# Expert-layer norm of a two-layer trunk: squares summed beside the preceding projection, inverse root applied to logits and token rows

## The edit

The channel sums move out of `moe`. A new class `Squares` runs in the preceding projection: after each chunk's last residual add, ScalarE squares the chunk and VectorE adds the square to a running sum of 128 channels by 320 tokens. In `moe`, three small matmuls sum that over channels, with tokens on the output's partitions. ScalarE and VectorE each multiply half of the chunks by the gain alone, and the inverse root, now one number for each token on its partition, is applied to the logits (VectorE) and to the token rows as ScalarE copies them.

```diff
+class Squares:
+    def __init__(self, m, ctx):
+        self.m = m
+        self.total = view(m.arena, 20480, T)
+        self.sq = view(m.arena, 20480 + T, 2, T)
+        self.made, self.added = (ctx.enter_context(signal(m, n)) for n in ("squares_made", "squares_added"))
+
+    def square(self, act, c):
+        if c >= 3:
+            act.wait_ge(self.added, c - 2)
+        out = self.sq[:, c % 2, :] if c else self.total
+        act.activation(out, self.m.x[:, c, :], ACT.Square).then_inc(self.made, 1)
+
+    def add(self, dve, c):
+        dve.wait_ge(self.made, c + 1)
+        dve.drain()
+        dve.tensor_tensor(self.total, self.total, self.sq[:, c % 2, :], ALU.add).then_inc(self.added, 1)
...
 def linear(...):   # scalar, then vector
+            if squares:
+                for c in range(DC):
+                    i, cb, t = c // (cbs * TPB), c // TPB % cbs, c % TPB
+                    act.wait_ge(by_dve[cb], (i + 1) * TPB + t + 1)
+                    squares.square(act, c)
...
+            if squares:
+                for n in range(DC):
+                    i, cb, t = n // (cbs * TPB), n // TPB % cbs, n % TPB
+                    dve.wait_ge(tile_done[cb], i * TPB + t + 1)
+                    dve.tensor_tensor(m.x[:, n, :], m.x[:, n, :], m.psum[:, cb * TPB + t, 0:T], ALU.add).then_inc(by_dve[cb], 1)
+                    if n >= 2:
+                        squares.add(dve, n - 1)
+                squares.add(dve, DC - 1)
+                return
...
 def moe(...):   # tensor
-            norm.tensor(pe)
+            for j, (t0, n) in enumerate(TILES):
+                mm = pe.matmul(m.psum[0:n, 7, 4 * j:4 * j + 4], squares_total[:, t0:t0 + n], m.ones[:, 0:4], start=True,
+                               stop=True)
+            mm.then_inc(sq_summed, 1)
             pe.wait_ge(w_in, 64)
             for c in range(DC):
-                pe.wait_ge(norm.normed, c + 1)
+                pe.wait_ge(x_scaled_dve if c % 2 else x_scaled_act, c // 2 + 1)
...
         def _(act):
-            norm.scalar(act)
+            for c in range(0, DC, 2):
+                act.activation(xn[:, c, :], m.x[:, c, :], ACT.Copy, scale=param(m, "norm_ffn_g", layer * DC + c)).then_inc(
+                    x_scaled_act, 1)
+            act.wait_ge(sq_var, 1)
+            act.activation(rstd[:, 0:2], rstd[:, 0:2], ACT.Sqrt)
+            act.activation(rstd[0:64, 2:3], rstd[0:64, 2:3], ACT.Sqrt).then_inc(sq_root, 1)
...
-                act.copy(rows, m.psum[0:n, i % 4, :].rearrange("t (q k c) -> t q k c", q=4, c=DC)).then_inc(tok_kept, 1)
+                if i == 0:
+                    act.wait_ge(rstd_made, 1)
+                act.activation(rows, m.psum[0:n, i % 4, :].rearrange("t (q k c) -> t q k c", q=4, c=DC), ACT.Copy,
+                               scale=rstd[0:n, j:j + 1]).then_inc(tok_kept, 1)
...
         def _(dve):
-            norm.vector(dve)
+            dve.wait_ge(sq_summed, 1)
+            dve.tensor_scalar(rstd[:, 0:2], m.psum[:, 7, 0:8:4], 1.0 / D, EPS, ALU.mult, ALU.add)
+            dve.tensor_scalar(rstd[0:64, 2:3], m.psum[0:64, 7, 8:9], 1.0 / D, EPS, ALU.mult, ALU.add)
+            dve.drain().then_inc(sq_var, 1)
+            for c in range(1, DC, 2):
+                dve.tensor_scalar(xn[:, c, :], m.x[:, c, :], param(m, "norm_ffn_g", layer * DC + c), None,
+                                  ALU.mult).then_inc(x_scaled_dve, 1)
+            dve.wait_ge(sq_root, 1)
+            dve.reciprocal(rstd[:, 0:2], rstd[:, 0:2])
+            dve.reciprocal(rstd[0:64, 2:3], rstd[0:64, 2:3])
+            dve.drain().then_inc(rstd_made, 1)
...
-                dve.tensor_tensor(logit[0:n, j, :], m.psum[0:n, 5, 20 * j:20 * j + 20], bias[0:n, :], ALU.add)
+                dve.scalar_tensor_tensor(logit[0:n, j, :], m.psum[0:n, 5, 20 * j:20 * j + 20], rstd[0:n, j:j + 1], bias[0:n, :],
+                                         ALU.mult, ALU.add)
...
 def gla(...):   # scalar, then vector
+            act.wait_ge(stored, 16 * (B + 1))
+            for c in range(DC):
+                act.wait_ge(out_added, 16 + c + 1)
+                squares.square(act, c)
...
             for t in range(16, 32):
                 add_out(t)
+                if t >= 18:
+                    squares.add(dve, t - 17)
+            squares.add(dve, DC - 1)
...
-    linear(nc, m, I["l1_w_down"][0][(H - 1) * DH:, :], HC, lambda k: xm[:, (H - 1) * HC + k, :])
+    linear(nc, m, I["l1_w_down"][0][(H - 1) * DH:, :], HC, lambda k: xm[:, (H - 1) * HC + k, :], squares=True)
```

More of the change, by code:

```diff
@@ L79 @@
 class Signals:
-    MOST = 76
+    MOST = 78
     def __init__(self, nc, count=140):
@@ L243, in vector, with linear @@
                                      self.rstd, ALU.mult, ALU.mult).then_inc(self.normed, 1)
-def linear(nc, m, weights, kc, rhs, copy_to=None, conv=None, norm=None):
+class Squares:
[13 more added lines that the diff above has]
+        dve.tensor_tensor(self.total, self.total, self.sq[:, c % 2, :], ALU.add).then_inc(self.added, 1)
+def linear(nc, m, weights, kc, rhs, copy_to=None, conv=None, norm=None, squares=False):
     kg = kc // KPS
@@ L271, in linear @@
         norm = Norm(m, ctx, *norm, m.XN) if norm else None
+        squares = Squares(m, ctx) if squares else None
         block = ctx.enter_context(nc.Block())
@@ L533, in moe @@
             sig(n) for n in names)
-        norm = Norm(m, ctx, "norm_ffn_g", layer * DC, xn)
+        squares_total = view(m.arena, 20480, T)
+        rstd = view(m.small, 1020, 3)
+        sq_summed, sq_var, sq_root, x_scaled_act, x_scaled_dve, rstd_made = (sig(n) for n in (
+            "sq_summed", "sq_var", "sq_root", "x_scaled_act", "x_scaled_dve", "rstd_made"))
         res_turned, res_kept, res_in_sem, gain_in, res_added, rows_sum, rows_sq, var, root, inverted, row_scaled, y_out_sem = (
@@ L1554, in gla @@
         out_landed = [ctx.enter_context(signal(m, f"out_landed{i}")) for i in range(3)]
+        squares = Squares(m, ctx)
         block = ctx.enter_context(nc.Block())
```

## The program it belongs to

```python
def rmsnorm(x, g):
    xf = x.astype(jnp.float32)
    y = xf * lax.rsqrt(jnp.mean(xf * xf, axis=-1, keepdims=True) + EPS)
    return (y * g.astype(jnp.float32)).astype(x.dtype)
...
    gp = jax.nn.softmax((xf @ w_rg).astype(jnp.float32) + b_rg.astype(jnp.float32), axis=-1)
    p_g, g_idx = lax.top_k(gp, 1)
...
    el = ((xf @ w_re).astype(jnp.float32) + b_re.astype(jnp.float32)).reshape(B * T, N_GROUPS, E_PER_GROUP)
...
    h = jax.nn.silu(jnp.einsum('nd,edf->nef', xf, w_gate)) * jnp.einsum('nd,edf->nef', xf, w_up)
    y = jnp.einsum('nef,efd->nd', h * gates[:, :, None].astype(h.dtype), w_down)
...
        x = x + y.astype(x.dtype)
        x = x + hier_moe(rmsnorm(x, norm_ffn_g[layer]), ...)
```

## Where the time went without the edit

| what | value |
|---|---|
| median of three runs | 3236.48 us |
| profiled execution, its own time | 3235.64 us |
| span of its trace | 3233.8 us |
| TensorE busy | 2869.3 us (89%) |
| VectorE busy | 1003.6 us (31%) |
| ScalarE busy | 507.6 us (16%) |
| mean granted TensorE clock | 0.935 |
| HBM read, written | 676.70 MB, 199.44 MB |
| first square of the norm, layers 0 and 1 | at 608.19 and 2805.79 us |
| first router matmul, layers 0 and 1 | at 624.98 and 2821.21 us |

### Profiler output for the unedited kernel

How to read it: one execution, slowest core, us unless ns; L and a number is a source line. 1 busy time by engine, 2 the same in 40 slices (tenths; PEclk the granted TensorE clock), 3 DMA queues, 4 the chain that set the end, 5 groups by cost and what they waited for, 6 DMA issues and landing times. The chain is left out here.

```text
span 3233.8 us, 34975 instructions
## 1 busy us (share of the span) xinstructions
PE 2869.3 (89%) x13359; PEld 1627.6 (50%) x13359; DVE 1003.6 (31%) x1990; ACT 507.6 (16%) x886; POOL 145.1 (4%) x159
## 2 busy tenths in 40 slices
PE   8999999889995999999978769987996996979993
PEld 5677766533333777666752254453444443543331
DVE  2102223211113222210045564455456443221113
ACT  2002210211112111001021131131113110031111
POOL 0000000000000000000000020002002000000001
PEclk9999999989996999999988779998998998989997
DMA  5333433588995332443319919956992995389997
GB/s 159 107 114 110 143 111 108 197 323 347 357 404 200 117 120 74 121 133 121 113 71 408 409 66 370 407 200 219 401 365 80 384 409 196 129 325 393 356 381 251
DMA packets 297233, 752.24 MB, mean 233 GB/s; under 512 B 45696, under 2 KB 105676, under 8 KB 287412
## 3 DMA queue, kind: packets, MB, share of 16 engines
q1 hardware_dynamic: 282348, 677.48, 57.0%
q0 software_dynamic: 8960, 65.02, 5.0%
q10 hardware_dynamic: 5792, 7.90, 0.7%
HBM read 676.70 MB, written 199.44 MB: 271 GB/s over the span
## 5 line engine op out<-in xcount | busy, mean ns | idle before, releaser
L2668 DVE SCALAR_TENSOR_TENSOR ring<-ring,small,psum 128x512 f32<-128x512 f32 x512 | 355.9, 744 | 411.9 <-PE psum L2610 411.1
L1257 PE MATMUL psum<-x_norm,ring 128*128 128x320 f32 x1280 | 347.7, 434 | 0.0
L1257 PEld LDWEIGHTS psum<-x_norm,ring 128*128 128x128 f32 x1280 | 244.0, 191 | 102.1 <-issue 1.9
L2014 PE MATMUL psum<-x_norm,ring 128*128 128x320 f32 x1024 | 278.9, 435 | 6.5 <-DMA ring<-in_l_w_up 6.5
L306 PE MATMUL psum<-x_norm,ring 128*128 128x320 f32 x1024 | 278.5, 435 | 4.0 <-DVE x_norm L242 4.0
L2014 PEld LDWEIGHTS psum<-x_norm,ring 128*128 128x128 f32 x1024 | 195.4, 191 | 88.7 <-DMA ring<-in_l_w_up 7.1
L306 PEld LDWEIGHTS psum<-x_norm,ring 128*128 128x128 f32 x1024 | 196.2, 192 | 86.3 <-issue 6.2
L2610 PE MATMUL psum<-ring 72*128 72x512 bf16 x512 | 184.7, 411 | 30.9 <-DVE ring L2668 22.0
L2599 PE MATMUL psum<-ring,x_norm 128*32 128x256 f32 x2048 | 176.0, 418 | 25.5 <-DMA ring<-in_state_mlstm_C 24.9
L701 PE MATMUL psum<-ring,x_norm 128*64 128x512 f32 x896 | 196.4, 594 | 0.0
L701 PE MATMUL psum<-arena,x_norm 128*64 128x512 f32 x768 | 168.9, 594 | 3.8 <-DMA arena<-in_moe_w_up 3.8
(11 more groups left out here) (456 smaller groups left out, 2958.5 us busy)
## 6 DMA issues: line engine op xcount, KB each, us to landing
ring<-in_state_mlstm_C SPq DMA_DIRECT2D x256, 512.0 KB, 7.7
out_s_m_C<-ring SPq DMA_DIRECT2D x256, 512.0 KB, 7.3
ring<-in_l_w_up SPq DMA_DIRECT2D x64, 1024.0 KB
ring<-in_moe_w_gate SPq DMA_DIRECT2D x112, 512.0 KB
ring<-in_moe_w_up SPq DMA_DIRECT2D x112, 512.0 KB
arena<-in_moe_w_down SPq DMA_DIRECT2D x112, 512.0 KB
arena<-in_moe_w_gate SPq DMA_DIRECT2D x96, 512.0 KB
arena<-in_moe_w_up SPq DMA_DIRECT2D x96, 512.0 KB
```

The costliest lines, as they stand in the source:

```text
L1257: mm = pe.matmul(m.psum[:, t, 0:T], slots[:, s, k, t * P:(t + 1) * P], m.XN[:, KPS * s + k, :], start=(s == 0 and k == 0), stop=(s == SLOT ...
L2014: mm = pe.matmul(m.psum[:, t, 0:T], slots[:, s, k, t * P:(t + 1) * P], m.XN[:, KPS * s + k, :], start=(s == 0 and k == 0), stop=(s == SLOT ...
L2668: dve.scalar_tensor_tensor(part_c, part_c, wcol[:, h, bass.ds(b, 1)], m.psum[:, 5 + e, :], ALU.mult, ALU.add).then_inc(updated, 1)
```

## Forecast, written ahead of the run

The prediction took the weight-load queue ahead of the token-row stores to hide the earlier router, leaving only the delayed block starts: 3236.5 + 2.8 + 1.1, about 3240.5 us, 8 times in 10 between 3233 and 3245.

## Timing with the edit

Run time stayed within half a per cent, up by 0.27%.

The changed kernel takes 3246.16 us (median of 13 runs, 3239.22 to 3251.04); the kernel before, measured beside it, takes 3237.31 us (13 runs). The ratio is 1.0027, with a 95% interval of 1.0019 to 1.0035: 8.85 us slower. The traced execution took 3251.04 us, 4.9 us above the median, so its span exceeds that of before (3233.8 us) by more than the change costs.

The account below looks back on a forecast made before the run.

Parts of the forecast that it names:

- the queue: Token-row stores stand behind 26 weight loads of 0.52 MB: 16.2 MB at 410 GB/s, 39.6 us, not before 2848.6.
- its sum: Delays of both expert blocks' starts added to the kernel before: 3236.5 + 2.8 + 1.1, about 3240.5 us.
- The router's head start brings nothing: Start of both expert blocks: router matmuls start roughly 8 and 9 us earlier, almost none of it reaching the end.
- The rival: Token-row store's landing follows the last token copy, not the queue: about 17 us forward, 3224 us; faster by over 0.2%: 0.14.
- The tails: Squares and additions behind the projections' last residual adds delay the blocks: about 2.8 us in layer 1, 1.1 in layer 0.
- Storing earlier only waits longer in the queue: Token-row stores in the expert blocks: issued earlier, they land no earlier, because the weight loads ahead set the landing.
- a fixed 3.8 us: Layer 1's load queue: residual rows of 1.6 MB share the engines with loads and token-row stores, 3.8 us.

Follow-up runs that it names:

- the early router alone: Kernel before plus the change, but the running sum made inside the expert block instead of in the projections: 3239.34 against 3237.09 us, ratio 1.0003.

## Looking back

### Why the prediction was right on the queue, and too low in its sum

The forecast was 3240.5 us, between 3233 and 3245: the blocks delayed by 3.9 us in all, and nothing gained or lost by the earlier router. The kernel took 3246.16 us (ratio 1.0027, 1.0019 to 1.0035), on the forecast side but 1.2 us outside the range, with 8.85 us lost where 4 were summed. Measured again it took 3242.76 us beside 3237.83 (1.0012, 1.0003 to 1.0022), a loss of 4.9 us, which the range holds. The loss is 5 to 9 us; what makes the two measurements differ is not known. One traced run of each (3251.04 and 3236.74 us) does not place it on the way that the change alters: from block start to gather they took 49.5 and 49.1 us in layer 0 and 54.5 and 54.8 us in layer 1, but 2151.6 and 2142.6 us from layer 0's gather to layer 1's block.

**Main cause.** The change shortens a path that did not end last, and lengthens one that did. The token rows' stores to HBM stand behind 26 loads of expert weights in SyncE's queue, so the router's head start (8.8 us in layer 0, 7.0 us in layer 1) was waited away there. From the block's start to the first gather of token rows layer 0 takes 49.1 to 49.6 us in eight traces, whether the router is early or late. With the stores moved ahead by eight loads it takes 39.4 us with the change and 46.7 us without it, and the routing ends last in both. With the stores in their old place the routing of layer 0 was ready 47.7 us into the block before the change and 39.6 us after it, so its lead over the gather only grew from 1.9 to 9.9 us. What the change adds lies at the end of the projections, where it puts off the start of all loads: by 1.2 and 2.4 us in the traces, and with the running sum alone added to the projections the kernel took 3240.86 us against 3237.09 (3.8 us, -0.3 to 6.5). In layer 1 the gather moved back as well, from 51.1 to 54.5 us behind the block's start.

**The router's head start brings nothing: right.** The prediction got this from 16.2 MB at 410 GB/s, 39.6 us, against a store that landed 47.1 us after the first load was issued. The 39.6 us are a lower bound: with 3.8 us for the residual rows, 3.7 us are left that the prediction did not derive. But the transfers leave no gap: in layer 0 the DMA engines moved 400 to 437 GB/s in every slice of 1.4 us from 618.0 to 653.6 us before the change, and 402 to 443 from 621.0 to 656.6 after it. The rival, that the store follows the last token copy, so that 17 us come forward and the kernel takes 3224 us, fell: in layer 1 the last store's wait behind the copies grew from 13.38 to 22.67 us. The Trainium skill, DMA: Bandwidth & Descriptors, section Queues, rings and completion order, says that each DMA engine takes a queue's descriptors in ring order; the trace agrees: in layer 0 the stores began to be issued 28.6 us into the block instead of 31.6, and the gather that waits for them came after 49.5 us instead of 49.6.

**The tails, the delay of the block's start by the last square and additions: right.** 2.8 us in layer 1 and 1.1 us in layer 0 were forecast; the traces show 2.4 and 1.2. The kernel with the sums alone lost 3.8 us, which fits, though its interval (the ratio's bounds times 3237) holds zero too.

**"Storing earlier only waits longer in the queue": the step that failed.** By it the early router cost nothing, and the stores of the residual's rows (1.57 MB from ScalarE, in layer 1 alone) stood as a fixed 3.8 us. It holds in layer 0, where there are no such stores. In layer 1 the way from block start to gather grew from 51.1 to 54.5 us, to 53.2 us with the early router alone and to 54.8 us in a second trace of the change. The routing is done earlier, and so are the residual rows' stores that follow it on ScalarE (the first 32.8 us into the block instead of 39.0), while the token rows still stand in SyncE's queue. With them held back until the token rows have landed, the way was 50.9 us. The landing gives their size: the last token-row store landed 47.1 us after the first weight load was issued before the change, 49.2 and 49.3 us after it, and 45.6 us after it with the residual stores held. So they cost 3.7 us behind the early router, and some 1.5 us before the change, by an estimate from these single traces. Of the 3.4 us this is 2.1 (49.2 less 47.1). The other 1.3 us is that in layer 1 the first weight load is issued 4.45 us after the block's start instead of 3.19, with one issue of 2.45 us between them (1.19 before). Why, no run shows; with the change in layer 1 alone that issue took 1.11 us, and the way was 53.2 us all the same.

What this step is worth at the end stays open. With the residual stores held back the changed kernel took 3241.75 us instead of 3242.76, 1.0 us and within the noise; the held stores then run beside the gather, which takes 8.4 us instead of 6.4. Of the 5 us by which the first measurement exceeds the sum, 3.4 us are seen on the way to layer 1's gather; for the rest no cause is shown.

**Whether the early router costs something by itself** is not shown clear of the noise. With the tails taken away it lost 2.2 us (-2.3 to 4.2). With the residual stores held back as well it lost 3.3 us (1.6 to 7.4), but there some 1.6 us lie in the gather that these held stores slow. That it gains more than 2.3 us with the token rows' stores in their old place is excluded.

**Whether an earlier gather would reach the end** the prediction took for granted in the rival with 3224 us, and gave no row for it. It does: with the stores ahead of the tenth unit instead of the fourteenth the changed kernel took 3226.37 us and the kernel before 3234.51 (3237.44 without either). The routing then ends last in both, so the same change is worth 8.1 us there.

### What to carry to other kernels

Before a path is shortened, look at what stands in the queue between its end and its consumer: here the bytes ahead of the store over the bandwidth of the stretch gave a lower bound of its landing (39.6 of 47.1 us), and data that was ready earlier did not move it. Two changes that each show no gain can gain together: the early router alone lost 2.2 us and the earlier stores alone gained 2.9 us, both within the noise, and the whole change with the earlier stores gained 11.1 us. Work that is moved out of a block into the one before delays the block by its tail, 1.2 and 2.4 us here. And when one step is made earlier, ask which other transfers it sets free, and in front of whom they then fall.

### What the runs showed of the hardware that had not been expected

An earlier issue did not only bring no earlier landing, it went with a later one: in layer 1 the last of the token rows' stores was issued 31.0 us into the block (2843.70) and landed 53.7 us into it (2866.37); before, it was issued at 36.9 us and landed at 50.3 us.

TensorE's granted clock was lower over the start of the expert blocks. The stretches below reach from the end of the projection past the gather, first in the kernel before, then in that after (the third number from the right is the clock as a share of full speed):

```profile
608.00:668.00 60.00, 39.48 (x177) 22.96 (x179) 22.38 (x82) 22.33 (x36) 2.79 (x8) 0.77 0.86 323
...
2804.00:2868.00 64.00, 42.58 (x207) 26.05 (x206) 23.80 (x85) 25.36 (x42) 3.03 (x8) 0.82 0.88 330
```

```profile
611.00:671.00 60.00, 27.31 (x143) 17.65 (x143) 14.46 (x75) 17.56 (x27) 2.37 (x7) 0.66 0.85 315
...
2809.00:2878.00 69.00, 33.52 (x176) 22.93 (x175) 18.14 (x83) 22.97 (x37) 2.35 (x8) 0.69 0.82 305
```

With the squares' matmuls gone, TensorE was busy for 27.3 us of 60 instead of 39.5 in layer 0, and the mean clock of the whole traced run went from 0.935 to 0.929. These shares are means over two levels: in layer 1 of the kernel after, stretches of 1 us show 0.50 (1.2 GHz) from 2821 to 2824 us, behind 7.6 us in which TensorE ran no matmul, and 1.00 (2.4 GHz) from 2825 to 2826. The first 64 expert matmuls of layer 0 took 14.93 us in the traced run after and 13.95 before, but they also took 14.95 us with the old norm kept in layer 0 (the change in layer 1 alone) and 14.49 us with the running sum alone, and those of layer 1 took 13.95 or 13.96 us in every trace. So this does not follow from the early router, and a cost of the clock at the end is not shown.
